# Reciprocal roots of one value per token, taken with tokens on partitions and spread to the features by TensorE

### What does this kernel compute?

```python
def rms_norm(x, g):                       # before and after every layer, and on the memory
    y = x32 * lax.rsqrt(jnp.mean(x32 * x32, -1, keepdims=True) + RMS_EPS)
    return y * g
def layer_norm(x, g, b):                  # in the convolution module
    y = (x32 - mean) * lax.rsqrt(var + LN_EPS) * g + b
...
def mixer_rwkv(...):                      # 16 heads of 64 features, two directions d
    for d in range(2):
        kk = k * kg
        kk = kk * lax.rsqrt(jnp.maximum(jnp.sum(kk * kk, -1, keepdims=True), 1e-24))
        wkv.append(wkv_scan(r, decay, kk, kk * a, v, k_eff, d == 1))
    y = wkv[0] + wkv[1]
    y = (y - mean) * lax.rsqrt(var + GN_EPS)     # group norm, per token and head
...
for l in range(4):
    h = rms_norm(x, pre_norm[l]) @ w_in
    br = concat([mixer(h), memory_attention(h, mem)]) * silu(gate)
    x = x + rms_norm(br @ w_out, post_norm[l])
```

### What was edited?

The squares become the stationary operand, 128 tokens (or 67) at a time, and one column of ones (two for heads) moves: the sum is one value per token, on the token's partition. ScalarE takes the root of that small tile from PSUM, scale and epsilon included; VectorE takes its reciprocal. TensorE then spreads it: the value, broadcast along the free axis, is stationary, and the identity moves. Users read the result from PSUM, or from a copy for the layer norm. The plans gain a step W for the spread, and are rearranged.

```diff
+            def token_sums(bank, src, k):
+                rows, parts = by_token(src.shape[-1])
+                for c in range(parts):
+                    ins = mm(ps[0:rows, bank, c:c + 1], src[:, c * rows:(c + 1) * rows], ones[:, 0:1],
+                             start=k == c == 0, stop=k == KD - 1 and c == parts - 1)
+                return ins
+            def spread_tokens(bank, heads, w, which=0):
+                rows, parts = by_token(w)
+                m = P // heads
+                for c in range(parts):
+                    for h in range(heads):
+                        at = c * heads + h
+                        ins = mm(ps[h * m:(h + 1) * m, bank, c * rows:(c + 1) * rows],
+                                 token_root[0:rows, which, at:at + 1].to_broadcast([rows, m]), ident[0:rows, 0:rows],
+                                 start=True, stop=True)
+                return ins
...
-                    mm(ps[:, 6, 0:w], ones, sq[:, k % 2, 0:w], start=k == 0, stop=k == KD - 1).then_inc(sq_used, 1)
+                    token_sums(TAKEN, sq[:, k % 2, 0:w], k).then_inc(sq_used, 1)
...
+                    def head_sums(bank, src):
+                        for c in range(N // P):
+                            ins = mm(ps[:, bank, 2 * c:2 * c + 2], src[:, c * P:(c + 1) * P], bones[:, 0:P:64],
+                                     start=True, stop=True)
+                        return ins
...
-                            mm(ps[:, 7, :], bones, tmp[:, :], start=True, stop=True).then_inc(kk_ss, 1)
+                            head_sums(7, tmp).then_inc(kk_ss, 1)
+                            yield
+                            pe.wait_ge(kk_inv, q * 2 + d + 1)
+                            spread_tokens(7, 2, N).then_inc(kk_wide, 1)
...
-                v_.do(ms_taken, ve.tensor_scalar(rstd[:, 0:w], ps[:, 6, 0:w], 1.0 / D, RMS_EPS, ALU.mult, ALU.add))
                 dve.wait_ge(root, q + 1)
-                v_.do(inverse, ve.reciprocal(rstd[:, 0:w], rstd[:, 0:w]))
+                v_.go(inverse, ve.reciprocal(token_root[0:rows, 0, 0:parts], token_root[0:rows, 0, 0:parts]))
+                dve.wait_ge(spread, q + 1)
...
-                            v_.go(kk_max, ve.tensor_scalar(tmp[:, :], ps[:, 7, :], 1e-24, None, ALU.max))
+                            v_.do(kk_max, ve.tensor_scalar(small, small, 1e-12, None, ALU.max))
+                            v_.go(kk_inv, ve.reciprocal(small, small))
                             yield
-                            dve.wait_ge(kk_root, q * 2 + d + 1)
-                            v_.do(prepared, ve.reciprocal(tmp[:, :], tmp[:, :]))
-                            v_.do(kk_done, ve.tensor_tensor(kk[:, :], kk[:, :], tmp[:, :], ALU.mult))
+                            dve.wait_ge(kk_wide, q * 2 + d + 1)
+                            v_.do(kk_done, ve.tensor_tensor(kk[:, :], kk[:, :], ps[:, 7, :], ALU.mult))
...
-                        v_.go(g_eps, ve.tensor_scalar(g_tmp[:, :], ps[:, 7, :], 1.0 / 64, GN_EPS, ALU.mult, ALU.add))
-                        v_.go(g_done, ve.reciprocal(g_tmp[:, 0:N // 2], g_tmp[:, 0:N // 2]))
-                        v_.do(g_done, ve.reciprocal(g_tmp[:, N // 2:N], g_tmp[:, N // 2:N]))
+                        v_.go(g_inv, ve.reciprocal(token_root[:, 1, :], token_root[:, 1, :]))
+                        dve.wait_ge(g_wide, p + 1)
...
-PE_PLAN = ({"S0": "p", "S1": "pg", "A2": "g", "A3": "U", "B1": "p", "B2": "p", "B3": "pp", "B4": "pp", "B5": "p",
-            "R0": "p", "U0": "p", "M0": "B", "M1": "Kp"},
+PE_PLAN = ({"S0": "p", "S1": "pg", "A2": "g", "A3": "g", "A4": "U", "B1": "p", "B2": "p", "B3": "pp", "B4": "pp", "B5": "p",
+            "R0": "p", "U0": "p", "M1": "BKp", "M2": "W"},
```

More of the change, by code:

```diff
@@ L78 @@
 GATES_LATE = (0, 1, 0, 0)
-BEHIND_STEPS = share((GATES_BEHIND[1] - GATES_LATE[1] + 3) * KD, 6)
-PE_PLAN = ({"S0": "p", "S1": "pg", "A2": "g", "A3": "U", "B1": "p", "B2": "p", "B3": "pp", "B4": "pp", "B5": "p",
-            "R0": "p", "U0": "p", "M0": "B", "M1": "Kp"},
+BEHIND_STEPS = share((GATES_BEHIND[1] - GATES_LATE[1] + 3) * KD, 8)
+PE_PLAN = ({"S0": "p", "S1": "pg", "A2": "g", "A3": "g", "A4": "U", "B1": "p", "B2": "p", "B3": "pp", "B4": "pp", "B5": "p",
+            "R0": "p", "U0": "p", "M1": "BKp", "M2": "W"},
            {"S0": "p", "S1": "pU", "B1": "pp", "B2": "pp", "B3": "pp", "B4": "pB", "B5": "K",
-            "R0": "p", "U0": "p", "M1": "p"})
+            "R0": "p", "U0": "p", "M1": "Wp"})
 LATE_PAIRS = 2
-LATE_PLAN = ({"S0": "pp", "S1": "pg", "A2": "g", "A3": "U", "A4": "p", "B1": "pp", "B2": "p", "B3": "p",
[1 row of a table removed]
+LATE_PLAN = ({"S0": "pp", "S1": "pg", "A2": "g", "A3": "g", "A4": "Up", "B1": "pp", "B2": "p", "B3": "p",
[1 row of a table added]
              {"S0": "pp", "S1": "pU", "A4": "p", "B1": "pp", "B2": "p", "B3": "pp", "B4": "pB", "B5": "K",
[1 row of a table removed]
-DVE_PLAN = ({"S1": "g", "L2": "g", "L3": "s", "L4": "gs", "L5": "gs", "M0": "g", "M1": "gs", "M2": "gs", "M3": "s"},
-            {"S1": "ss", "L1": "s", "L2": "s", "L3": "s", "L5": "s", "M0": "s", "M1": "s", "M2": "s", "M3": "s"})
-ACT_PLAN = ({"A1": "g", "A3": "gs", "M0": "s", "M3": "s"}, {"S1": "s", "A4": "s", "M1": "s"})
[1 row of a table added]
+DVE_PLAN = ({"S1": "g", "L2": "g", "L3": "g", "L4": "gs", "L5": "gs", "M0": "s", "M1": "ss", "M2": "s", "M3": "s"},
+            {"S1": "s", "L1": "s", "L2": "s", "L3": "s", "L5": "s", "M0": "s", "M1": "s", "M2": "s", "M3": "s"})
+ACT_PLAN = ({"A1": "g", "A2": "g", "A4": "s", "M0": "s", "M1": "s"}, {"S1": "ss", "A4": "s", "M0": "s", "M3": "s"})
 TAKEN_IN = {"S0": "S1", "S1": "A1", "A1": "A2", "B1": "A2", "B2": "A3", "B3": "A4", "A4": "A5", "B4": "A5", "B5": "M0",
-            "R0": "M0", "U0": "M1", "M0": "M1", "M1": "M2", "M2": "M3"}
-POOL_PLAN = ({1: 1, 2: 1, 4: 1, 5: 3}, {2: 1, 3: 1})
+            "R0": "M0", "U0": "M1", "M1": "M2", "M2": "M3"}
+POOL_PLAN = ({1: 1, 2: 1, 5: 4}, {2: 1, 3: 1})
 FIRST_GAP = (10, 0, 0, 8)
@@ L109 @@
 NA_GAPS = [5] * 12 + [6] * 12 + [10] * 4 + [9] * 4
-LAST_STEPS = (8, 14)
-PREPARED = 17
-GN_DONE = 5
+LAST_STEPS = (8, 8, 8)
+PREPARED = 15
+GN_DONE = 3
 PAIR_TILES = {0: 2, 1: 3, 2: 3}
@@ L197, in trunk_kernel @@
         pick_c = sb("pick_c", WINDOWS)
+        eps = sb("eps", 3)
+        token_root = sb("token_root", 2, 8)
         ident, ones, bones = square[:, 0, :], square[:, 1, :], square[:, 2, :]
@@ L285, in trunk_kernel @@
         cols_done, cols_taken = sem("cols_done"), sem("cols_taken")
-        sq_ready, sq_used, ms_taken, root, inverse, scaled, normed, picked = (sem(n) for n in
-            ("sq_ready", "sq_used", "ms_taken", "root", "inverse", "scaled", "normed", "picked"))
+        sq_ready, sq_used, eps_set, root, inverse, spread, kept_done, scaled, normed, picked = (sem(n) for n in
+            ("sq_ready", "sq_used", "eps_set", "root", "inverse", "spread", "kept_done", "scaled", "normed", "picked"))
         sc_done, sc_biased, sc_max, ex_done, p_inv, p_done, tp_done, pt_done, av_done, gated = (
@@ L295, in trunk_kernel @@
         tap_ready, tap_added, pool_sum = sem("tap_ready"), sem("tap_added"), sem("pool_sum")
-        mean_done, centred, lsq_ready, lsq_used, l_ms, l_root, l_inv, l_scaled, l_silu, l_gated = (sem(n) for n in
-            ("mean_done", "centred", "lsq_ready", "lsq_used", "l_ms", "l_root", "l_inv", "l_scaled", "l_silu", "l_gated"))
+        mean_done, centred, lsq_ready, lsq_used, l_root, l_inv, l_spread, l_kept, l_scaled, l_silu, l_gated = (sem(n) for n in
+            ("mean_done", "centred", "lsq_ready", "lsq_used", "l_root", "l_inv", "l_spread", "l_kept", "l_scaled", "l_silu", "l_gated"))
         w_zero, lora_mix, lora_shift, lora_act = (sem(n) for n in ("w_zero", "lora_mix", "lora_shift", "lora_act"))
@@ L300, in trunk_kernel @@
             ("shifted", "mixed", "up_done", "up_act", "summed", "less", "decays"))
-        ke_raw, kk_raw, kk_sq, kk_ss, kk_max, kk_root, kk_done, prepared, bon_in, bon_ps, bon_done = (sem(n) for n in
-            ("ke_raw", "kk_raw", "kk_sq", "kk_ss", "kk_max", "kk_root", "kk_done", "prepared", "bon_in", "bon_ps", "bon_done"))
+        ke_raw, kk_raw, kk_sq, kk_ss, kk_root, kk_max, kk_inv, kk_wide, kk_done, prepared, bon_in, bon_ps, bon_done = (sem(n) for n in
+            ("ke_raw", "kk_raw", "kk_sq", "kk_ss", "kk_root", "kk_max", "kk_inv", "kk_wide", "kk_done", "prepared", "bon_in", "bon_ps", "bon_done"))
         q_pairs, q_turn, q_masked, q_turned, q_levels = (sem(n) for n in
@@ L307, in trunk_kernel @@
             ("c_r", "c_rt", "c_u", "c_ut", "c_s", "c_st", "c_y", "c_yt", "c_aged"))
-        g_mean, g_centred, g_sq, g_var, g_eps, g_root, g_done = (sem(n) for n in
-            ("g_mean", "g_centred", "g_sq", "g_var", "g_eps", "g_root", "g_done"))
+        g_mean, g_centred, g_sq, g_var, g_root, g_inv, g_wide, g_done = (sem(n) for n in
+            ("g_mean", "g_centred", "g_sq", "g_var", "g_root", "g_inv", "g_wide", "g_done"))
```

(105 more changed lines are left out.)

### What does the profiler show before the change?

One profiled execution on the slowest core, in us unless ns is written; L12 is line 12 of the kernel. 1 busy time (PEld: TensorE's weight loads), 2 busy tenths in 40 slices (PEclk: granted clock), 3 DMA queues, 4 the chain that ended last, 5 costly groups with the idle time before them and its releaser, 6 DMA issues.

```text
span 2005.4 us, 43905 instructions; the slowest of 8 cores (1980.4 to 2005.4 us)
## 1 busy us (share of the span) xinstructions
PE 1719.3 (86%) x16720; PEld 1136.0 (57%) x16720; DVE 1057.3 (53%) x1780; ACT 664.4 (33%) x1454; POOL 483.5 (24%) x441
## 2 busy tenths in 40 slices
PE   8976788799989999898988898999998688877966
PEld 5432333575433666666666666666645565556965
DVE  3399972405224466676766667675438133224642
ACT  2233325322533333333333334342221132212752
POOL 2265520330030323232323333231110000110100
PEclk9987778899998789999999999999999798887987
DMA  5211111224121010101010101000032332223532
GB/s 170 74 52 42 42 43 34 77 68 137 53 83 45 2 36 2 37 2 36 2 36 2 37 3 36 23 15 22 24 122 70 126 101 78 80 72 108 180 113 75
DMA packets 34368, 118.40 MB, mean 59 GB/s; under 512 B 4889, under 2 KB 8601, under 8 KB 33116
## 3 DMA queue, kind: packets, MB, share of 16 engines
q1 hardware_dynamic: 34164, 115.60, 18.2%
HBM read 111.49 MB, written 4.10 MB: 58 GB/s over the span
## 4 chain that ended last, share of the span: by engine, by line
PE 50%; DVE 15%; issue 13%; DMA 11%; ACT 8%; POOL 2%; DVEq 0%; ACTq 0%; SPq 0%; POOLq 0%
PE ps L466 17%; PE ps L795 15%; DMA na_bias<-in_bias 8%; PE ps L541 3%; PE ps L525 3%; DMA ring<-in_w_c 3%; DVE sg L1675 3%; PE ps L569 2%; PE ps L826 2%; POOL na_bm L1365 1%; DVE z_out L1563 1%; PE ps L513 1%; PE ps L558 1%; ACT L1197 1%; PE ps L774 1%
## 5 line engine op out<-in xcount | busy, mean ns | idle before, releaser
L466 PE MATMUL ps<-xn,ring 128*128 128x512 f32 x1168 | 598.2, 655 | 53.2 <-ACT z_in L993 43.0
L466 PEld LDWEIGHTS ps<-xn,ring 128*128 128x128 f32 x1168 | 227.4, 206 | 311.8 <-issue 304.6
L1426 POOL TENSOR_TENSOR lev<-ab,level 128x256 f32<-128x256 f32 x192 | 146.6, 764 | 419.2 <-DVE ab L1729 359.3
L466 PE MATMUL ps<-loc_n,ring 128*128 128x134 f32 x768 | 114.3, 309 | 46.8 <-DMA ring<-in_w_c 43.0
L466 PEld LDWEIGHTS ps<-loc_n,ring 128*128 128x128 f32 x768 | 106.6, 216 | 54.0 <-issue 53.4
L1744 DVE TENSOR_TENSOR inv_t<-inv_t,ps 128x256 f32<-128x256 f32 x160 | 64.6, 406 | 129.7 <-PE ps L795 128.0
L1230 ACT ACTIVATE prod<-ps 128x256 f32<-128x256 f32 x160 | 60.5, 384 | 210.0 <-PE ps L795 205.6
L795 PEld LDWEIGHTS ps<-inv,lev 64*64 64x64 f32 x2560 | 85.4, 137 | 68.5 <-issue 67.3
L795 PE MATMUL ps<-inv_t,prod 64*64 64x64 f32 x2560 | 98.8, 227 | 20.9 <-ACT prod L1230 19.9
L1563 DVE SCALAR_TENSOR_TENSOR z_out<-z_pad,apar,z_out 128x512 f32<-128x512 f32 (+1 forms) x136 | 114.0, 839 | 0.2 <-issue 0.2
L795 PEld LDWEIGHTS ps<-inv_t,prod 64*64 64x64 f32 x2560 | 88.1, 139 | 41.8 <-issue 40.7
(11 more groups left out here) (212 smaller groups left out, 3124.0 us busy)
## 6 DMA issues: line engine op xcount, KB each, us to landing
ring<-in_w_a SPq DMA_DIRECT2D x56, 512.0 KB, 3.6
ring<-in_w_b SPq DMA_DIRECT2D x37, 512.0 KB, 3.7
ring<-in_w_c SPq DMA_DIRECT2D x36, 512.0 KB, 18.2
ring<-in_w_out SPq DMA_DIRECT2D x16, 640.0 KB, 4.0
ring<-in_w_out SPq DMA_DIRECT2D x20, 512.0 KB, 3.6
ring<-in_w_mem SPq DMA_DIRECT2D x16, 512.0 KB, 3.6
na_bias<-in_bias SPq DMA_DIRECT2D x8, 536.0 KB
xT<-in_x SPq DMA_DIRECT2D x4, 512.0 KB, 10.1
```

The lines of the kernel that those rows point to most:

```text
L466: ins = mm(ps[:, n % 2, 0:w], ring[:, n % RING, k * P:(k + 1) * P], src[:, k, 0:w], start=k == 0, stop=k == KD - 1)
L1426: g_.do(q_levels, nc.gpsimd.tensor_tensor(lev[:, d, v % 2, :, :], ab[:, d, :, 0:C], level[:, d, v, :].unsqueeze(1).to_broadcast([P, QUAD, ...
```

### How fast was the old version?

| | |
|---|---|
| time, median of 3 | 2006.74 us (2006.17 to 2007.58) |
| the profiled execution's own time | 2006.97 us |
| span of its slowest core | 2005.4 us (the cores: 1980.4 to 2005.4) |
| PE / PE weight loads / DVE / ACT / POOL busy | 1719.3 / 1136.0 / 1057.3 / 664.4 / 483.5 us |
| DVE reciprocal of 128x512: RWKV keys, token norms | 53.7 us (x16), 16.8 us (x5) |
| DVE reciprocal of 128x256, group norm | 13.7 and 13.6 us (x8 each) |
| chain that ended last | PE 50%, DVE 15%, issue 13%, DMA 11%, ACT 8% |

### What was predicted before the run?

It took a serial VectorE and ScalarE chain to bound the token norms and mainly TensorE the RWKV layer; 2006.7 less 15 (norms) and 17 (RWKV) gave about 1975 us, 8 times in 10 between 1950 and 1996 us.

### What happened to the run time?

The kernel now needs 2.0% more time.

The changed kernel took 2050.11 us (2041.73 to 2054.26) beside 2007.16 us of the kernel before on the same chip: 1.0201 times as long, 95% interval 1.0148 to 1.0253. On two other chips it was 1.0059 (1.0037 to 1.0081) and 1.0054 (1.0038 to 1.0071). So it was slower on each of three chips, by 0.5% to 2%.

A forecast was written before the change was run, and what follows sets the result against it.

The forecast's parts named there:

- The step that failed: Token norms: 512-token norms gain about 3 us each; five plus first layer norm give 13 us, narrow ones 2 us.
- The same step, second part: Token norms: TensorE waits during the serial VectorE and ScalarE chain, 4.7 us for one norm of 512 tokens.
- The RWKV layer: RWKV layer: 45 us of TensorE's idle time come back, new TensorE products cost 28 us; some 17 us gained.
- The named way to the other side: RWKV layer: TensorE pays 43 us, hardly 25 us come back; with norms' 15 us less, 2010 us; slower 0.05.

### Why was the prediction wrong?

**The main cause.** The change made the kernel slower because it let TensorE's granted clock fall. The token sums load each tile of squares and move a single column through it. In the 64 passes of the sum ahead of layer 1 TensorE was busy without a gap, but only with loads, and the granted clock fell from 1.00 to 0.50 (1.2 GHz): 0.64 on average and 11.15 us, beside 1.00 and 8.02 us for the same passes with 128 columns moved. With 128 columns, loads, passes and values unchanged, the kernel was as fast as before or a little faster (1.0005, interval 0.9992 to 1.0017; 0.9995, 0.9976 to 1.0014; and 0.996, 0.993 to 0.9991, on three chips), where the change as it stands took 1.0059 and 1.0054 on the two of them on which both were run. The change in the norms alone cost 1.0123 (1.0076 to 1.0171), that in the RWKV layer alone nothing (0.9993, 0.9978 to 1.0009). The Trainium skill, "TensorE: Matmul & The Clock Gate", Part 1, says that the default state of the array's clock is throttled and activity releases it. The traces agree: ahead of the first record of the clock the one-column passes took 0.21 us each, as long as at 0.50, and that record, a rise to 1.00, came at 33 to 38 us with one column and at 9 to 23 us with 128. They show besides that weight loads with one column each did not hold the clock.

**What the clock explains, and what not.** The forecast stood for 0.984 of the kernel before (1975 of 2006.7 us). On the second chip the change took 1.0059, and 0.9995 with 128 columns in the sums. So 0.6% of the distance is the clock's, and 1.5%, some 30 us, are gains that did not come with the clock held up either; the next three paragraphs are on both. The first chip's loss of 2.0% holds another 1.4%, of which the last paragraph tells.

**The step that failed: about 3 us gained by each norm of 512 tokens, 15 us in all.** The forecast replaced 4.7 us of epsilon, root and reciprocal by small ones at 0.3 us, and that part was nearly right: 0.27 and 0.19 us. It charged one spread at 0.9 us and nothing for the sums or the clock. The spread took 2.05 us at the low clock and 0.89 to 1.13 at 1.00. At the first norm after layer 0 (core 4) the piece of the chain that the forecast summed, from the end of the sum to the end of the reciprocal or of the spread, took 6.3 us before, 4.1 us in the changed kernel and 3.2 us with 128 columns: 3 us less, as forecast, once the clock is up. What failed lies around it. A tile's sum of eight passes took 0.80 us while the clock still was 1.00, no more than the product it replaced (1.97 us for two tiles), but 64 in a row took 9.39 to 13.46 us, against 7.80 to 8.02 with 128 columns and 8.66 for the products of the kernel before. On the second chip this and what ran slow behind it cost 10 us at the start of the program, 8 us between layers 0 and 1 and 6 us between layers 1 and 2 (core 0: 49.1, 111.0 and 73.8 us for 38.4, 103.1 and 67.5).

**The same step, second part: the wait had been filled.** The forecast had TensorE waiting while VectorE and ScalarE did the norm. With the clock held up the norms between layers 0 and 1 still gained nothing: 104.4 us beside 103.1. In the kernel before TensorE was busy for 28.6 of the 34 us around these norms (core 4, the first two numbers of each row are the stretch and TensorE's busy time):

```profile
446.00:462.00 16.00, 15.24 (x77) 12.20 (x77) 7.09 (x7) 4.43 (x7) 0.00 (x0) 1.00 0.17 63
462.00:480.00 18.00, 13.38 (x57) 7.22 (x56) 14.32 (x18) 6.32 (x11) 0.00 (x0) 0.99 0.19 61
```

While VectorE took reciprocals, TensorE had been computing the next layer's memory keys and values. Once they were short, that work stood in the chain itself: 8.60 and 3.59 us ahead of the sum and twice 1.79 us around its spread. Whether moving these fillers too would shorten the chain wasn't tried. The layer norm of layer 0 is the one place that gained about what was forecast: 85.7 us with 128 columns beside 90.3 with the RWKV part alone (core 0).

**The RWKV layer: costs right, gain too large.** The forecast took 28 us for TensorE's new products and 45 us, half of its idle time, as coming back: 17 us gained. With the change in the RWKV layer alone the kernel took 0.9993 of its time before. The spread did cost 1.02 us each, 24 us for 24 of them. But in 800 us of the loop TensorE's idle time went only from 77 to 62 us, though VectorE was rid of 82 us, and the loop from 805.2 to 801.5 us. The reciprocal of 3.36 us stood in the chain each time, but other waits ended close behind it. Three groups of the kernel before in 900 to 1100 us (busy us, mean ns of one, idle before and its releaser), then of the changed kernel:

```profile
L795 PE MATMUL ps<-inv_t,prod 64*64 64x64 f32 x640 | 24.1, 223 | 6.1 <-ACT prod L1230 6.0
...
L795 PE MATMUL ps<-state,ar 64*64 64x64 f32 x128 | 9.0, 229 | 7.3 <-DVE state L1769 7.3
...
L795 PE MATMUL ps<-rhs,inv_t 64*64 64x64 f32 x120 | 8.4, 245 | 0.0
```

```profile
L849 PE MATMUL ps<-inv_t,prod 64*64 64x64 f32 x640 | 23.5, 221 | 5.8 <-ACT prod L1291 5.8
...
L849 PE MATMUL ps<-state,ar 64*64 64x64 f32 x128 | 9.1, 229 | 2.1 <-DVE state L1829 1.5 <-DVE state L1826 0.6
L849 PE MATMUL ps<-rhs,inv_t 64*64 64x64 f32 x136 | 8.8, 232 | 5.2 <-ACT rhs L1297 4.9
```

The wait for VectorE's state shrank from 7.3 to 2.1 us, that for ScalarE's product stayed, and one for ScalarE's right-hand side of 5.2 us came where there had been none.

**The named way to the other side** was TensorE paying 43 us in the RWKV layer for 25 that come back, 2010 us. The result did come out on that side, but by another way: the RWKV layer alone cost nothing (0.9993), and the forecast had no term for the clock.

**What stays open.** On the first chip the loss was 2.0%, not 0.6%. There, from the norms on, the clock came back to 0.81 instead of 1.00, for 83 us on end and more; the projections of layer 1 took 190.5 us for 171.7. The kernel before showed 0.81 on that chip too, on cores 4 to 7 for 281 to 290 us in all and on cores 0 to 3 not at all; the changed kernel on all eight, 143 to 601 us. On the three other chips five profiles of eight had none; the norms alone and the changed kernel had 128 to 132 us on cores 6 and 7, and one with 128 columns 145 to 150 us on six cores. So 0.81 comes without one-column sums too; whether they bring it on could not be shown. The Trainium skill, "TensorE: Matmul & The Clock Gate", Part 1, tells in its note on the peak-current limiter of 13/16 as a third state that takes a whole die. The traces agree in the value (0.81) and not in the die: it came by pairs of cores (143 and 144 us on cores 0 and 1 of the changed kernel, 429 and 430 us on cores 2 and 3).

### What carries over to other kernels?

A sum that swaps its operands, so that the data is loaded and one column moves, looks as cheap as the product that it replaces when one is priced alone (0.80 us beside about 1); a run of them is priced at the clock that they leave behind (9.39 to 13.46 us for eight, beside 8.66), with the work after them. If such a run can't be avoided, moving more columns through each load, even useless ones, can be the faster form (7.80 to 8.02 us); how few columns suffice wasn't tried. And before an engine's wait is counted as gain, look at what the other engine does in it: a filled wait gives back only what isn't filled.

### What did the runs show of the hardware that was not expected?

- One-column passes with a load each: 0.10 us each at a granted clock of 1.00 (0.80 us for 8), 0.15 to 0.21 us in a run of 64 (9.39 to 13.46 us); at 0.50 0.21 us each. With 128 columns each took 0.12 to 0.13 us in a run of 64 (7.80 and 8.02 us): moving 128 times as much was faster.
- The clock column does not hold at the very start: in the changed kernel it shows 1.00 for the first 50 us, though the passes from 17 us on took 0.21 us each, as long as at 0.50. The first clock record of that core lies at 37 us; ahead of it the durations tell more.
- The level 0.81 came by pairs of cores (0 and 1, 2 and 3, 4 and 5, 6 and 7), each pair within 8 us of the same total in every profile that had it.
- Two products side by side in the two halves of the array: the 16 passes of the two-head spread took 1.02 us, hardly more than the 8 passes of a one-head spread at full speed (0.89 us).
